# Scan steps, early cache copies, the second inner unit and the attention rows reordered in a hybrid attention and state-space decode step

## The diff under test

- Start: unit 1 does one step in each round of the modulation loop (two in the last) where it did up to two; two more are put ahead of the last step of unit 0 and the rest follow it. The high part of unit 2's weights is written in two pieces, the first ahead of unit 0's eviction, the second behind it.
- Cache copies: the ten of units 1 to 10 go to units 75 to 84; the others stay.
- VectorE: two steps of the prompt attention that form the heads' shares (offsets 4 and 10) run ahead of the decode grains of the same half, not behind them.
- Scan: `low_rows` runs ahead of all odd scan steps, but for the last group; in `outputs` the matmul for the carried state and the transpose come ahead of the heads' matmuls; the final state's transposes move from step 17 to step 18, and from bank Y to X[0].
- Attention output: the first four row blocks are split ahead of the eviction of the last input unit.

```diff
@@ sync engine: store of the final states
-                if o == 18:
+                if o == 19:
                     sp.wait_ge(st_c, g + 1)
@@ gpsimd: cache copies
-                if 1 <= u < 11 or 85 <= u < A0 or B0 <= u:
+                if 75 <= u < A0 or B0 <= u:
@@ scalar engine: high parts of the weights
-            def high(u):
+            def high(u, parts=(0, 1)):
...
-                for part in range(2):
+                for part in parts:
@@ scalar engine: scan
                 if o == 17:
-                    act_e.wait_ge(st_t, g + 1)
-                    nc.scalar.activation(Sout, Y[:, 0:2 * P]..., ACT.Copy).then_inc(st_c, 1)
...
                 if o == 18:
+                    act_e.wait_ge(st_t, g + 1)
+                    nc.scalar.activation(Sout, X[0][:, P:3 * P]..., ACT.Copy).then_inc(st_c, 1)
@@ scalar engine: split_oa and the loop over units
                     if k == 4:
+                        store_unit(A0 - 1)
                         high(A0 + 1)
...
-                if KINDS[u] not in "ABO":
+                if u == 0:
+                    high(2, (0,))
+                if KINDS[u] not in "ABO" and u != A0 - 1:
                     store_unit(u)
...
-                if u + 2 < NU and u + 1 not in (A0, O0):
+                if u == 0:
+                    high(2, (1,))
+                elif u + 2 < NU and u + 1 not in (A0, O0):
                     high(u + 2)
@@ tensor engine: modulation loop
-                for _ in range(2):
-                    if k >= 2 + LAG and second < k - 1:
+                for _ in range(2 if k == KT - 1 else 1):
+                    if k >= 2 + LAG:
                         both_halves(1, second)
                         second += 1
             both_halves(0, KT - 2)
+            for _ in range(2):
+                both_halves(1, second)
+                second += 1
             both_halves(0, KT - 1).then_inc(used, 1)
             for k in range(second, KT):
                 mm = both_halves(1, k)
@@ tensor engine: scan
                 if i == 0:
                     after(pe, cb_m, 5 * g)
+                    after(pe, st_c, g - 1)
...
                     pe.wait_ge(bt, 5 * g + 4 + i)
+                    if i:
+                        after(pe, st_c, g)
...
+                if i:
+                    pe.wait_ge(xe, 5 * g + i + 1)
+                    if i == 3:
+                        pe.wait_ge(sd, 7 * g + 3)
+                    else:
+                        pe.wait_ge(sn_a, 4 * g + (0, 1, 2, 2, 3)[i])
+                    nc.tensor.matmul(Z[:, 0:256], Bt[:, i, :], xde, start=True, stop=True).then_inc(stt, 1)
+                    pe.wait_ge(rc, 4 * g + i)
+                    mm = nc.tensor.transpose(Y[:, 2 * P:3 * P], carry, ident[:, :])
                 for h in range(4):
...
-                if i:
-                    pe.wait_ge(rc, 4 * g + i)
-                    mm = nc.tensor.transpose(Y[:, 2 * P:3 * P], carry, ident[:, :])
...
-                if i:
-                    pe.wait_ge(xe, 5 * g + i + 1)
...
-                    nc.tensor.matmul(Z[:, 0:256], Bt[:, i, :], xde, start=True, stop=True).then_inc(stt, 1)
...
-                if o == 17:
+                if o == 18:
+                    pe.wait_ge(sd, 7 * g + 7)
+                    pe.wait_ge(bt, 5 * min(g + 2, SG))
+                    for j in range(2):
+                        mm = nc.tensor.transpose(X[0][:, (1 + j) * P:(2 + j) * P], St[:, j * P:(j + 1) * P], ident[:, :])
+                    mm.then_inc(st_t, 1)
                     pe.wait_ge(yd, 10 * g + 10)
                     pe.wait_ge(yz, 10 * g + 8)
-                    pe.wait_ge(sd, 7 * g + 7)
-                    for j in range(2):
-                        mm = nc.tensor.transpose(Y[:, j * P:(j + 1) * P], St[:, j * P:(j + 1) * P], ident[:, :])
-                    mm.then_inc(st_t, 1)
@@ vector engine: `attention` is cut in two; offsets 4 and 10 go to shares_of_heads, 8, 12 and the row steps stay
-            def attention(half):
+            def shares_of_heads(half):
...
-                if o in (7, 11):
+                if o in (7, 11) and g == SG - 1:
                     low_rows(g, o // 11)
...
+                shares_of_heads(half)
                 for n in grains.get(half - KEYS0, ()):
                     key_grain(n)
...
+                for g, o in ssm_steps(half):
+                    if o in (7, 11) and g < SG - 1:
+                        low_rows(g, o // 11)
                 for g, o in ssm_steps(half):
                     if half % 2:
                         ssm(g, o)
```

More of the change, by code:

```diff
@@ L1219, in ssm @@
                 if o == 17:
-                    act_e.wait_ge(st_t, g + 1)
-                    nc.scalar.activation(Sout, Y[:, 0:2 * P].rearrange("p (j n) -> p j n", j=2), ACT.Copy).then_inc(st_c, 1)
                     act_e.wait_ge(yz, 10 * g + 10)
@@ L1226, in ssm @@
                 if o == 18:
+                    act_e.wait_ge(st_t, g + 1)
+                    nc.scalar.activation(Sout, X[0][:, P:3 * P].rearrange("p (j n) -> p j n", j=2), ACT.Copy).then_inc(st_c, 1)
                     act_e.wait_ge(ss_t, g + 1)
@@ L1666, in ssm @@
                     outputs(g, (o - 7) // 2)
-                if o == 17:
+                if o == 18:
[4 more added lines that the diff above has]
+                    mm.then_inc(st_t, 1)
                     pe.wait_ge(yd, 10 * g + 10)
                     pe.wait_ge(yz, 10 * g + 8)
-                    pe.wait_ge(sd, 7 * g + 7)
-                    for j in range(2):
-                        mm = nc.tensor.transpose(Y[:, j * P:(j + 1) * P], St[:, j * P:(j + 1) * P], ident[:, :])
-                    mm.then_inc(st_t, 1)
-                if o == 18:
                     pe.wait_ge(ysum, g + 1)
-                    pe.wait_ge(st_c, g + 1)
                     pe.wait_ge(sn_a, 4 * g + 4)
@@ L1713, in out_steps @@
                     if k == 0 and g == 0:
+                        pe.wait_ge(st_c, SG)
                         pe.wait_ge(mr_d, 2 * (KT - 2) + 1)
@@ L2034, in attention @@
                            kept[:, a, :].unsqueeze(1).unsqueeze(3).broadcast_to((P, 2, 4, 4)), ALU.mult).then_inc(ls_v, 1)
[L2035 to L2045, removed]
                 if (h := head_of(half, 10)) is not None:
@@ L2057, in attention @@
                     TT(oU, oU, weight.rearrange("p a s -> p s a").unsqueeze(3).broadcast_to((P, 4, 2, E)), ALU.mult).then_inc(ls_v, 1)
+            def attention(half):
+                if (h := head_of(half, 8)) is not None:
+                    own, other = stats(h)[:, 0], stats(h)[:, 1]
+                    dve.wait_ge(at_t, 2 * h + 1)
+                    TT(spread.rearrange("p (a x y) -> p a x y", a=2, y=4), turned[:, 0:64].rearrange("p (a x y) -> p a x y", a=2, y=4),
+                       kept.unsqueeze(2).broadcast_to((P, 2, 8, 4)), ALU.mult).then_inc(ls_v, 1)
+                    dve.wait_ge(ls_v, 11 * h + 3)
+                    TR(other.rearrange("p a z x -> p (a z x)"), spread.rearrange("p (x y) -> p x y", y=4), AX, ALU.add).then_inc(ls_v, 1)
+                    dve.wait_ge(ls_v, 11 * h + 4)
+                    TT(top, own[:, :, 0, :], other[:, :, 0, :], ALU.max).then_inc(ls_v, 1)
+                    dve.wait_ge(ls_v, 11 * h + 5)
+                    TT(share, stats(h)[:, :, :, 0, :], top.unsqueeze(1).broadcast_to((P, 2, 2, 4)), ALU.subtract).then_inc(ls_v, 1)
                 if (h := head_of(half, 12)) is not None:
```

## The computation

```python
h = rmsnorm(x, g_pre) * (1 + scale) + shift            # scale, shift, gate from silu(c) @ w_ada
q, k, v, z_a, z_b, xbc, dt_raw, r_a, r_b = split(h @ w_in)
# A) dilated window attention, three (window, dilation) groups, 8 heads of 128;
#    the group outputs are weighted by the softmax of their log-sum-exps
o_a = sum(softmax(lses) * outs) * silu(z_a);  p_a = o_a @ w_o_a
# B) depthwise conv of width 4, then a chunked scan (8 groups, 32 heads of 64, state 128)
y_diag = einsum(cb, decay, xdt)
states = einsum(bc, decay_states, xdt)                 # carried from chunk to chunk
y = y_diag + y_off + xs * d_skip
yn = grouped_rmsnorm(y * silu(z_b)) * g_ssm;  p_b = yn @ w_o_b
out = (sigmoid(r_a) * p_a + sigmoid(r_b) * p_b) @ w_o
y_out = x + gate * rmsnorm(out, g_post)
# also returned: the key and value caches moved on by 8 rows, conv rows, scan states
```

## Baseline

| what | value |
|---|---|
| time, median of 3 runs | 2919.79 us (2917.94 to 2921.14) |
| the profiled execution's own time / its span | 2917.62 us / 2915.5 us |
| TensorE matmul busy | 2850.1 us (98%) |
| TensorE weight loads busy | 2746.0 us (94%) |
| VectorE / ScalarE / GpSimd busy | 1972.6 / 863.1 / 1227.5 us (68% / 30% / 42%) |
| mean granted clock of TensorE | 0.994 |
| chain that ended last | PE 83%, DVE 8%, DMA 5% |
| moved by DMA | 704.84 MB, mean 242 GB/s |
| DMA rate in slices 10 to 12 of 40 (656 to 875 us) | 163, 137 and 153 GB/s |

### Profiler output for the unedited kernel

The page is one execution under the profiler, slowest core; times in us unless marked ns, Lnnn a source line. Parts: engine busy times, 40 slices in busy tenths (PEclk is TensorE's granted clock), DMA queues, the critical chain, the costliest instruction groups (busy, mean ns, idle before and its releaser), DMA issues.

```text
span 2915.5 us, 51425 instructions
## 1 busy us (share of the span) xinstructions
PE 2850.1 (98%) x21776; PEld 2746.0 (94%) x21776; DVE 1972.6 (68%) x2288; ACT 863.1 (30%) x1337; POOL 1227.5 (42%) x582
## 2 busy tenths in 40 slices
PE   6999999999999999999999999999999999999998
PEld 5888899999999999999999999999999999999886
DVE  7304799999977999889885867787777865212202
ACT  3111122232223322333222234343433443212222
POOL 1233354433443344444454544444454434434432
PEclk9999999999999999999999999999999999999999
DMA  9879787665458986666667666666656665866543
GB/s 401 328 268 350 308 294 244 220 210 163 137 153 263 300 277 218 221 237 241 264 231 248 254 228 228 220 230 229 226 212 225 239 227 200 314 251 258 229 179 145
DMA packets 334490, 704.84 MB, mean 242 GB/s; under 512 B 175658, under 2 KB 244130, under 8 KB 284898
## 3 DMA queue, kind: packets, MB, share of 16 engines
q1 hardware_dynamic: 158292, 475.78, 45.9%
q0 software_dynamic: 5248, 174.60, 14.9%
q10 hardware_dynamic: 170720, 51.16, 7.3%
HBM read 632.42 MB, written 245.17 MB: 301 GB/s over the span
## 4 chain that ended last, share of the span: by engine, by line
PE 83%; DVE 8%; DMA 5%; issue 1%; ACT 1%; POOL 1%; SPq 0%; ACTq 0%; DVEq 0%; POOLq 0%
PE acc L1499 22%; PE acc L1501 22%; PE acc L1500 22%; DVE side L1937 1%; DMA side<-in_keys_t 1%; DMA side<-in_vals_t 1%; DVE side L1940 1%; DVE side L2145 1%; POOL w_lo L965 1%; DMA w_raw<-in_w_ada_t 1%; DMA side<-in_w_ada_t 1%; DVE side L2283 1%; PE ps_s L1610 1%; PE ps_s L1367 1%; ACT w_hi L1022 1%
## 5 line engine op out<-in xcount | busy, mean ns | idle before, releaser
L965 POOL TENSOR_TENSOR w_lo<-w_raw,w_hi 128x1024 fp32r<-128x1024 f32 (+1 forms) x412 | 1076.3, 2632 | 1604.6 <-ACT w_hi L1022 1604.6
L1499 PE MATMUL acc<-act,w_hi 128*128 128x288 f32 x5744 | 1708.9, 298 | 8.7 <-POOL w_lo L965 8.7
L1500 PE MATMUL acc<-act,w_hi 128*128 128x288 f32 x5744 | 1693.4, 295 | 0.0
L1501 PE MATMUL acc<-act,w_lo 128*128 128x288 f32 x5744 | 1693.3, 295 | 0.0
L1499 PEld LDWEIGHTS acc<-act,w_hi 128*128 128x128 f32 x5744 | 1079.5, 188 | 29.2 <-issue 14.0
L1500 PEld LDWEIGHTS acc<-act,w_hi 128*128 128x128 f32 x5744 | 1079.5, 188 | 1.8
L1501 PEld LDWEIGHTS acc<-act,w_lo 128*128 128x128 f32 x5744 | 1079.2, 188 | 0.0
L1022 ACT ACTIVATE w_hi<-w_raw 128x1024 fp32r<-128x1024 f32 (+2 forms) x414 | 400.0, 1015 | 473.5 <-PE acc L1501 183.8
L1937 DVE TENSOR_TENSOR side<-side 128x2048 f32<-128x2048 f32 x96 | 273.6, 2850 | 64.8 <-DMA side<-in_vals_t 62.7
L1908 DVE TENSOR_TENSOR side<-side 128x2048 f32<-128x2048 f32 x96 | 259.2, 2700 | 60.1 <-DMA side<-in_keys_t 57.0
L1103 ACT ACTIVATE ev<-acc 128x576 f32<-128x576 f32 x112 | 73.0, 652 | 705.7 <-PE acc L1501 693.9
(11 more groups left out here) (359 smaller groups left out, 2712.2 us busy)
## 6 DMA issues: line engine op xcount, KB each, us to landing
w_raw<-in_w_in_t SPq DMA_DIRECT2D x158, 1024.0 KB, 7.6
out_s_kv<-in_cache_a_w POOLq DMA_DIRECT2D x80, 1632.0 KB, 9.2
side<-in_keys_t SPq DMA_DIRECT2D x52, 1024.0 KB, 7.5
side<-in_vals_t SPq DMA_DIRECT2D x52, 1024.0 KB, 7.8
out_s_kv<-in_cache_a_w POOLq DMA_DIRECT2D x24, 1344.0 KB, 8.5
w_raw<-in_w_ada_t SPq DMA_DIRECT2D x18, 1024.0 KB, 12.7
w_raw<-in_w_gate_t SPq DMA_DIRECT2D x16, 1024.0 KB, 9.5
w_raw<-in_w_o_b_t SPq DMA_DIRECT2D x16, 1024.0 KB, 7.8
```

The source lines that it names most:

```text
L965: nc.gpsimd.tensor_tensor(dst, slot(s)[:, ks, 0:cols], wh[:, u % 2, ks, 0:cols].bitcast(F32), ALU.subtract).then_inc(lo, 1)
L1499: nc.tensor.matmul(out, wh[:, c, k, 0:cols], high, start=(k == 0), stop=False)
L1500: nc.tensor.matmul(out, wh[:, c, k, 0:cols], low, start=False, stop=False)
L1501: mm = nc.tensor.matmul(out, wl[:, c, k, 0:cols], high, start=False, stop=(k == kt - 1))
```

## A guess before measuring

The prediction took TensorE, busy 98% of the span, as the bound nearly everywhere. Its terms, 3 + 6 + 6 + 4 = 19 us, led from 2920 to 2901 us, range 2889 to 2912 us.

## On the chip

The kernel now needs 0.58% less time.

| | before | after |
|---|---|---|
| median of 5 runs | 2921.14 us (2917.94 to 2923.89) | 2905.56 us (2896.00 to 2907.08) |
| the profiled execution's own time / its span | 2917.62 / 2915.5 us | 2896.00 / 2893.9 us |
| TensorE weight loads busy | 2746.0 us (94%) | 2737.3 us (95%) |
| mean granted clock | 0.994 | 0.996 |

The ratio is 0.9942, with a 95% interval of 0.9926 to 0.9957: 0.58% faster, some 17 us. The other four (2902.3 to 2907.1 us) have no trace; their mean granted clock was 0.992 to 0.995.

The account below looks back on a forecast made before the run.

Parts of the forecast that it names:

- The heads' shares: Fold's 7.8 us of waits for VectorE: the shares overtake a grain; VectorE nearly full, part comes back elsewhere; 6 us won.
- The early copies: Windows 210:220 and 240:250: without the copies weights come in time, 6 us won; units 75 to 84 cost nothing.
- The start: Unit 2's wait of up to 3.3 us for its low part is covered by unit 1's lagging steps; 3 us won.
- The scan: Waits for the low rows are 6.0 us, of which 4 us won; the new order of matmuls is neutral.
- The way to the other side: In each of 32 scan chunks the state matmul waits about 0.8 us for VectorE and GpSimd; 26 us, giving 2927 us.

## Review

### Why the prediction held in its sum and missed in two of its terms

The main cause of the 0.58% is the order on VectorE: the two steps that form the heads' shares run ahead of the decode grains. With this part alone the kernel took 2908.24 us against 2919.94 us, ratio 0.9953 (0.9936 to 0.9969), and its trace wins 12.0 us at four places.

- *The forecast as a whole*: 19 us won, 2901 us, in a range of 2889 to 2912 us. Measured were 2905.56 us. Two errors of opposite sign are in it: the heads' shares brought 12 us and not 6, and the moved copies brought nothing in sum and not 6. That they cancel is luck.
- *The heads' shares, counted at 6 us because VectorE is nearly full and part would come back elsewhere*: that the wait goes was right, that half of it comes back was not. All of it was won: 12.0 us in the trace of the part alone, 13.7 us by its ratio. The waits of TensorE for this add up to 7.8 us only. What they cost is more: the wait of 3.3 us at unit 66 cost 5.2 us, that of 2.1 us at unit 74 cost 3.9 us. The granted clock fell behind both, in before after unit 66 to 0.64 over four microseconds, which held 23 matmuls where 31 would fit. Nothing came back elsewhere: with this part alone TensorE had no wait between 1000 and 1400 us, though VectorE was busy 29.4 of 30 us over 1105:1135.
- *The early copies, 6 us won and nothing lost, as units 75 to 84 lie where DMA moves little*: this step failed. The gain was there, 7.4 us over units 8 to 13 in the trace of after, since the weights no longer come late (5.2 us to landing where they took 9.9). Only 4.1 us of it are the move's in the changed kernel: with the ten copies put back it still won 3.3 us there, and the new start alone shortened the same waits too. The cost was not nil. With the copies alone moved the kernel took 2935.48 us, 0.49% slower than before; the trace loses 21.7 us over units 80 to 83. The prediction took slices 10 to 12 of the page (656 to 875 us, 137 to 163 GB/s) for the place of these units. Unit 75 starts at 1138.9 us, and from 1160 to 1260 us DMA moves 211 GB/s already in before: the units' weights, the values of the decode attention and the prompt attention's stores. There the moved copies doubled the time of a values' load to landing from 7.4 to 14.1 us, and one DMA issue on ScalarE took 8.2 us, where the longest in before took 4.1. With the moved copies cut from 1632 to 96 KB each the loss was gone (2913.41 us), so it is their bytes. With the copies moved VectorE got its values late, the shares stood behind the grain that waited for these values, and TensorE waited 13.9 us for the shares.
- *Why the change gains all the same*: with the shares ahead of the grains, late values hold up the grain but no longer the matmuls of the heads (the fold) behind it. In the changed kernel the same crowding (values landing after 13.7 us, one ScalarE issue of 13.2 us) costs TensorE one wait of 2.4 us and 4.2 us in all, not 21.7. The fold has no wait left in this kernel. So the two parts are coupled, and most of the copies' loss was hidden by the shares; this is read from the traces, as no run has these two parts alone together. Putting the ten copies back into the changed kernel gave 2898.12 us, ratio 0.9934 (0.9912 to 0.9955), against 0.9942 (0.9926 to 0.9957) with them moved: no gain of the move can be seen. By the medians it costs 7 us, by the ratios 2 us, and the traces have it 2.7 us the other way, so whether it costs anything stays open.
- *The start, counted at 3 us*: 2.9 us by unit 3 in the trace of after, 1.9 us with this part alone, where the whole time did not differ measurably (ratio 0.9999, 0.9989 to 1.0008). The reason stands, the bubble and its slow clock are gone (110:116 holds 47 matmuls, not 19); the whole time cannot show a part of this size.
- *The scan, counted at 4 us for the low rows and nothing for the matmul order*: 4.0 us with the low rows alone, 4.3 us in the whole change.
- *The way to the other side, new waits for VectorE and GpSimd ahead of the heads' matmuls, 26 us*: it did not come. The scan of the whole change is 0.3 us faster than with the low rows alone.
- *The attention rows, not counted*: units 160 to 163, around the step in question, last 41.0 us in before, 41.9 us in after, 43.6 us in the changed kernel with the copies put back, and 43.1 to 44.4 us in the five traces without this part. So the trace of before is the quickest of all here, and those five lose 2.1 to 3.4 us against it, with nothing in their edits that would explain it. The part was not tried alone, and what it gives stays open.

The Trainium skill, "Perfetto Trace Analysis", section "Identifying the Most-Contended Engine", says that the busy share of matmuls tells little of the headroom and that of the weight loads more. The trace agrees, though by little: matmul busy is 98% both before and after, while the weight loads went from 94.2% to 94.6% of the span (2746.0 of 2915.5 us, 2737.3 of 2893.9 us).

### What to carry to other kernels

Where an engine that is itself well loaded forms a small result that the bottleneck waits for, put that step ahead of the long work of the same period: here 12 us for a change of order. It also kept a later delay from reaching the bottleneck: late values cost 21.7 us in the old order and 4.2 us in the new one. Before bulk copies are moved into a "quiet" stretch, place that stretch by the start times of the units and look at the windows there, not at a slice of the page; and try such a move alone, as another part of a change can hide what it costs: here it cost 0.49% by itself. A wait of TensorE is priced by the matmuls that are missing from its window, not by its own length: here 7.8 us of waits were worth 12.0 us.

### What was not expected of the hardware

- Issuing a DMA on ScalarE takes about 0.5 us here. Where the DMA engines were 0.9 to 1.0 busy over tens of microseconds, single issues took 8.2 us (copies alone moved) and 13.2 us (the kernel after); the longest in before was 4.1 us. Long issues are not the moved copies' alone: 6.3 us with the shares alone moved, 6.5 us with the copies put back. Everything behind them in ScalarE's program waited, the weights' high parts among it.
- A load of 1 MB of values went from 7.4 to 14.1 us (median to landing) when copies of 1.6 MB each ran beside it.
- Waits of TensorE of 3.3 and 2.1 us cost 5.2 and 3.9 us, with the granted clock under 1.00 behind them (0.64 over 1020:1024, 0.66 over 1135:1140).
